# A state-space and convolution decoder layer on eight cores: splitting weights seven steps ahead, B blocks first, banks emptied at once, the last LayerNorm on three engines, states stored by pairs

## What was changed

- The rounding and the two subtractions of a split step are issued up to seven steps ahead of it (LEAD), as far as the four high buffers allow, instead of at it. The first slab keeps a lead of 0.
- The four blocks of the first B slab come at once behind the block of dt; seven light blocks follow, and the rest of them is mixed with the first x slab. The stages of dt move to earlier steps, and the input state is loaded behind seven more blocks of weights.
- A split slab's banks are emptied one step after its last step, and its convolution follows two steps a tile.
- TensorE makes 8 matmuls on zeros before its first step.
- The last tiles of both LayerNorms are summed by small matmuls against 1/2048 instead of by reductions on VectorE. In the last LayerNorm the mean is subtracted while ScalarE takes the root, VectorE scales 10 tiles of 16 to the end, and ScalarE does scale and bias of the other 6; the output is stored in two parts.
- The new states are stored by pairs of groups between the loads (eight stores of 512 KB instead of two of 2048 KB at the end).

```diff
+LEAD = 7
+WARM = 8
...
 RUNS = (
-    (B_SLAB, (("c", 0), ("c", 1))),
-    (X_SLAB, (("z", 0), ("gate", 0))),
+    (B_SLAB, ()),
+    (X_SLAB, (("c", 0), ("c", 1), ("z", 0), ("gate", 0))),
...
     _light = [b for part in _parts for b in _slabs(*part)]
+    if _i == X_SLAB:
+        BLOCKS.extend(_light[:7])
+        _light = _light[7:]
     for _n, _b in enumerate(_split):
         BLOCKS.append(_b)
...
+ROUND_AT = {}
+for _k, _s in enumerate(SPLIT_STEPS[1:], 1):
+    _lead = LEAD if _s > LAST["slab", SPLIT_SLABS[0]] else 0
+    ROUND_AT.setdefault(max(_s - _lead, SPLIT_STEPS[max(_k - HIGHS, 0)] + 1), []).append(_s)
...
-    x_to_back=2, dt_bias=2, dt_exponentials=3, dt_ratio=3, dt_series=3, dt_series_end=6, dt_steps=6, fold_rows=10,
-    conv_rows=7, dt_turned=10, dt_per_token=12, dt_sums=14, decay_to_end=16, dt_per_channel=18,
+    x_to_back=2, dt_bias=2, dt_exponentials=3, dt_ratio=3, dt_series=3, dt_series_end=4, dt_steps=5, fold_rows=9,
+    conv_rows=6, dt_turned=7, dt_per_token=8, dt_sums=8, decay_to_end=9, dt_per_channel=9,
...
+LAST_STAGES = (*NORM_STAGES[:5], ("act", "y_scale"))
...
+STATE_AT = next(offset for _, name, _, offset in GROUP_STAGES if name == "gate_y")
+STORES_BEHIND = {}
+for _pair in range(G // 2 - 1):
+    _step = anchors(SLAB_OF["z", X_SLAB + 2 * _pair + 1])["turn"] + STATE_AT
+    STORES_BEHIND.setdefault(LOAD_OF[_step + 1] + RING, []).append(_pair)
...
-        spread = 1 if begin["turn"] - begin["first"] < 10 else 2
         for t in range(WIDE // P):
-            put("act", begin["first"], "evacuate", n, t)
-            put("dve", begin["first"] + t * spread, "convolve", n, t)
-        put("pool", begin["first"], "save_rows", n)
+            put("act", begin["end"] + 1, "evacuate", n, t)
+            put("dve", begin["end"] + 2 + 2 * t, "convolve", n, t)
+        put("pool", begin["end"] + 3, "save_rows", n)
         if SLABS[n][1] >= B_SLAB:
-            put("act", begin["first"] + 4 * spread, "silu_b", n)
+            put("act", begin["end"] + 11, "silu_b", n)
...
-            put("act", summed + 5, "silu_c", i)
+            put("act", summed + 2, "silu_c", i)
...
+            def store_states(pair):
+                groups = slice(2 * pair, 2 * pair + 2)
+                sp.wait_ge(st_read, groups.stop)
+                sp.dma_start(O["ssm_p"][:, groups], ssm_out[:, groups]).then_inc(stored, 16)
+                sp.wait_ge(red_done, groups.stop)
+                sp.dma_start(O["ssm_s"][:, groups], state[:, groups]).then_inc(stored, 16)
...
+            for n in range(6, 13):
+                load(n)
             sp.dma_start(state, A["state"]).then_inc(st_in, 16)
-            for n in range(6, len(LOADS)):
+            for n in range(13, len(LOADS)):
                 load(n)
+                for pair in STORES_BEHIND.get(n, ()):
+                    store_states(pair)
                 if n == FFN_ROWS_BEHIND:
                     sp.wait_ge(branch_added, 4 * len(BATCHES))
                     sp.dma_start(ffn_in, A["ffn_rows"]).then_inc(ffn_loaded, 16)
-            sp.wait_ge(st_read, G)
-            sp.dma_start(O["ssm_p"], ssm_out).then_inc(stored, 16)
-            sp.wait_ge(ty_ready, G)
-            sp.dma_start(O["ssm_s"], state).then_inc(stored, 16)
+            store_states(G // 2 - 1)
...
-            sp.wait_ge(ln_dve, 4)
-            sp.wait_ge(ln_pool, 2)
-            sp.dma_start(O["y"], res).then_inc(stored, 16)
-            sp.wait_ge(stored, 8 * 16)
+            sp.wait_ge(ln_dve, 3)
+            sp.dma_start(O["y"][:, Y_PARTS[0]], res[:, Y_PARTS[0]]).then_inc(stored, 16)
+            sp.wait_ge(y_scaled, 1)
+            sp.dma_start(O["y"][:, Y_PARTS[1]], res[:, Y_PARTS[1]]).then_inc(stored, 16)
+            sp.wait_ge(stored, (G + 7) * 16)
...
             def ln_sums(n):
                 pe.wait_ge(ln_ssum, n + 1)
-                pe.matmul(ssd[:, P:P + 2 * N], ones, lnr[:, 2:4].rearrange("p a i -> p (a i)"), start=True, stop=False)
+                pe.wait_ge(mean_ready, 1)
+                for h in range(0, P, HALF):
+                    for bank, row in ((ssd, 2), (grp[0], 3)):
+                        pe.matmul(bank[h:h + HALF, P:P + N], mean_of[:, h:h + HALF], lnr[:, row], start=True, stop=False)
+                pe.wait_ge(slab_summed, TURNS[SLAB_OF[("out", "down")[n], 3]] + 1)
+                for m in range(KT - 4, KT):
+                    for h in range(0, P, HALF):
+                        pe.matmul(ssd[h:h + HALF, P:P + N], mean_of[:, h:h + HALF], res[:, m], start=False, stop=m == KT - 1)
                 pe.wait_ge(ln_last_sum, n + 1)
-                pe.matmul(ssd[:, P:P + 2 * N], ones, lnr[:, 4:6].rearrange("p a i -> p (a i)"), start=False, stop=True
-                          ).then_inc(ln_sums_mm, 1)
+                for m in range(KT - 4, KT):
+                    for h in range(0, P, HALF):
+                        ins = pe.matmul(grp[0][h:h + HALF, P:P + N], mean_of[:, h:h + HALF], lsq[:, m], start=False,
+                                        stop=m == KT - 1)
+                ins.then_inc(ln_sums_mm, 1)
...
+            pe.wait_ge(idle_clear, 1)
+            for _ in range(WARM):
+                pe.matmul(turned[:, :], slab_sb[:, 1, 0:P], slab_sb[:, 0], start=True, stop=True)
...
+            def y_scale(n):
+                act.wait_ge(y_rest, 1)
+                c = C_LN + 2 * KT * n
+                for m in range(Y_PARTS[1].start, Y_PARTS[1].stop):
+                    ins = act.activation(res[:, m], res[:, m], ACT.Identity, bias=par[:, c + KT + m:c + KT + m + 1],
+                                         scale=par[:, c + m:c + m + 1])
+                ins.then_inc(y_scaled, 1)
...
-                if s < N_STEPS and SPLIT[s]:
-                    round_high(s)
+                for r in ROUND_AT.get(s, ()):
+                    round_high(r)
...
             def ln_last(n):
                 dve.wait_ge(slab_summed, TURNS[SLAB_OF[("out", "down")[n], 3]] + 1)
-                then(dve.tensor_tensor(lsq[:, LAST_TILES], res[:, LAST_TILES], res[:, LAST_TILES], ALU.mult))
-                dve.tensor_reduce(lnr[:, 4], res[:, LAST_TILES].rearrange("p m i -> p i m"), AX_X, ALU.add)
-                dve.tensor_reduce(lnr[:, 5], lsq[:, LAST_TILES].rearrange("p m i -> p i m"), AX_X, ALU.add
+                dve.tensor_tensor(lsq[:, LAST_TILES], res[:, LAST_TILES], res[:, LAST_TILES], ALU.mult
                                   ).then_inc(ln_last_sum, 1)
 
             def ln_variance(n):
                 dve.wait_ge(ln_sums_mm, n + 1)
-                then(dve.tensor_scalar(lnr[:, 6:8], ssd[:, P:P + 2 * N].rearrange("p (a i) -> p a i", a=2), 1.0 / D_MODEL,
-                                       None, ALU.mult))
+                then(dve.tensor_copy(lnr[:, 6], ssd[:, P:P + N]))
                 then(dve.tensor_tensor(lnr[:, 8], lnr[:, 6], lnr[:, 6], ALU.mult))
-                dve.scalar_tensor_tensor(out=lnr[:, 9], in0=lnr[:, 7], scalar=EPS, in1=lnr[:, 8], op0=ALU.add,
+                dve.scalar_tensor_tensor(out=lnr[:, 9], in0=grp[0][:, P:P + N], scalar=EPS, in1=lnr[:, 8], op0=ALU.add,
                                          op1=ALU.subtract).then_inc(ln_var, 1)
+                if n == 1:
+                    then(dve.tensor_tensor(res, res, per_token(lnr[:, 6], KT), ALU.subtract))
+
+            def y_scale():
+                dve.wait_ge(ln_sd, 2)
+                dve.reciprocal(lnr[:, 11], lnr[:, 10]).then_inc(ln_rstd, 1)
+                dve.wait_ge(ln_rstd, 2)
+                mine, theirs = Y_PARTS
+                dve.tensor_tensor(res[:, theirs], res[:, theirs], per_token(lnr[:, 11], KT - mine.stop), ALU.mult
+                                  ).then_inc(y_rest, 1)
+                then(dve.tensor_tensor(res[:, mine], res[:, mine], per_token(lnr[:, 11], mine.stop), ALU.mult))
+                then(dve.tensor_tensor(res[:, mine], res[:, mine], ln_columns(1, 0)[:, mine], ALU.mult))
+                dve.tensor_tensor(res[:, mine], res[:, mine], ln_columns(1, 1)[:, mine], ALU.add).then_inc(ln_dve, 1)
...
-                if s < N_STEPS and SPLIT[s]:
-                    low_part(s)
+                for r in ROUND_AT.get(s, ()):
+                    low_part(r)
...
```

More of the change, by code:

```diff
@@ L252 @@
                ("pool", "ln_scale"))
+LAST_STAGES = (*NORM_STAGES[:5], ("act", "y_scale"))
 AFTER_NORM = dict(
+    y_scale=3,
     sum=1, ln_shift=0, ln_first_total=2, ln_first_mean=2, ln_first_centre=3, residual=6, ln_first_square=6,
@@ L332, in plan @@
             ln = 0 if kind == "out" else 1
-            for engine, name in NORM_STAGES:
+            for engine, name in NORM_STAGES if ln == 0 else LAST_STAGES:
                 put(engine, e + AFTER_NORM[name], name, ln)
@@ L368, in bass_hybrid_layer @@
         place[0] = max(place[0], at_valid + (4 * T + 31) // 32 * 32)
+        mean_of = sb("ones_by_channels", [P])
         ident, low, ones, select = (con[:, k:k + P] for k in (K_ID, K_LOW, K_ONE, K_SEL))
@@ L506, in bass_hybrid_layer @@
```

(38 more changed lines are left out.)

## What the kernel has to compute

```python
def layer(x, s_ssm, s_conv, s_pool, s_ffn, start_pos, lw):
    ...
    proj = x @ w_in
    z, xbc, dt_raw, pool_in, gate_raw = jnp.split(proj, IN_SPLITS, axis=-1)
    xbc, new_conv = causal_dwconv(xbc, s_conv, conv_w, conv_b)
    xbc = jax.nn.silu(xbc)
    xs, bm, cm = jnp.split(xbc, (D_INNER, D_INNER + N_GROUPS * D_STATE), axis=-1)
    ...
    dt = jax.nn.softplus(dt_raw.astype(jnp.float32) + dt_bias.astype(jnp.float32))
    a = -jnp.exp(a_log.astype(jnp.float32))
    y, new_ssm = ssd_scan(xs, dt, a, bm, cm, s_ssm)
    y = y + d_skip.astype(jnp.float32)[:, None] * xs.astype(jnp.float32)
    y = gated_rmsnorm(y.reshape(bsz, l, D_INNER), z, norm_w).astype(x.dtype)
    y_a = y @ w_br
    y_b, new_pool = pool_mix(pool_in, s_pool, start_pos, w_pool, pool_scale)
    g_a, g_b = jnp.split(jax.nn.sigmoid(gate_raw + b_gate), 2, axis=-1)
    mix = (g_a * y_a + g_b * y_b) @ w_out
    x1 = layer_norm(ALPHA * x + mix, ln1_g, ln1_b)
    h, new_ffn = causal_dwconv(x1 @ w_up, s_ffn, fconv_w, fconv_b)
    hg, hv = jnp.split(h, 2, axis=-1)
    x2 = layer_norm(ALPHA * x1 + (jax.nn.silu(hg) * hv) @ w_down, ln2_g, ln2_b)
    return x2, new_ssm.astype(x.dtype), new_conv, new_pool, new_ffn
```

## The kernel as it stood

| what | value |
|---|---|
| median of 3 runs | 1061.31 us (1059.97 to 1113.07) |
| profiled execution, its own time | 1056.93 us |
| its span on the slowest core | 1054.8 us |
| TensorE busy | 842.4 us (80%) |
| VectorE, ScalarE, GpSimd busy | 290.1, 236.7, 294.6 us |
| DMA moved | 335.86 MB, mean 318 GB/s |
| chain that ended last | DMA 42%, PE 37%, POOL 6%, issue 5%, DVE 4%, ACT 4% |
| last split step (L684 to L686) | near 544 us |
| last weight block landed | near 1041 us |

### Its profile

One profiled execution on the slowest core, in us unless ns is written; L12 is line 12 of the kernel. 1 busy time (PEld: TensorE's weight loads), 2 busy tenths in 40 slices (PEclk: granted clock), 3 DMA queues, 4 the chain that ended last, 5 costly groups with the idle time before them and its releaser, 6 DMA issues.

```text
span 1054.8 us, 13687 instructions; the slowest of 8 cores (1045.6 to 1054.8 us)
## 1 busy us (share of the span) xinstructions
PE 842.4 (80%) x5622; PEld 440.6 (42%) x5622; DVE 290.1 (28%) x593; ACT 236.7 (22%) x376; POOL 294.6 (28%) x456
## 2 busy tenths in 40 slices
PE   5699899998998999999997966766666666666664
PEld 5476666666666666656662311211111111111111
DVE  5442425354615343433334403000000000000012
ACT  3133415242523342234242000100000000000000
POOL 1245243534423524254323001222322222300000
PEclk9999899999999999999998998999999999999998
DMA  8999779998898799998999999999999999999998
GB/s 270 339 345 316 247 260 311 327 297 272 288 330 252 261 325 312 323 345 278 321 322 296 343 346 338 341 343 344 334 341 344 343 330 349 344 339 327 334 338 323
DMA packets 47662, 335.86 MB, mean 318 GB/s; under 512 B 5296, under 2 KB 6384, under 8 KB 8048
## 3 DMA queue, kind: packets, MB, share of 16 engines
q1 hardware_dynamic: 47600, 334.98, 94.6%
HBM read 329.90 MB, written 5.06 MB: 318 GB/s over the span
## 4 chain that ended last, share of the span: by engine, by line
DMA 42%; PE 37%; POOL 6%; issue 5%; DVE 4%; ACT 4%; SPq 1%; ACTq 0%; POOLq 0%; DVEq 0%
DMA w_raw<-in_weights 42%; PE acc L673 16%; PE grp L684 6%; PE grp L685 6%; PE grp L686 6%; PE turned L705 1%; ACT w_high L837 1%; POOL state_c L1374 1%; POOL state_s L1372 1%; POOL x_dt_end L1351 1%; ACT x L869 1%; DVE w_low L983 1%; POOL state_add L1371 1%; POOL state_s L1369 1%; ACT conv_in L868 1%
## 5 line engine op out<-in xcount | busy, mean ns | idle before, releaser
L673 PE MATMUL acc<-w_raw,x 128*36 128x512 f32 (+1 forms) x704 | 171.4, 603 | 85.2 <-DMA w_raw<-in_weights 80.7
L684 PE MATMUL grp<-x_pack,w_high 128*128 128x258 f32 x640 | 192.3, 300 | 33.8 <-DVE w_low L983 21.6
L685 PE MATMUL grp<-x_pack,w_high 128*128 128x258 f32 x640 | 188.2, 294 | 0.0
L1303 POOL TENSOR_TENSOR w_low<-w_raw,w_high 128x384 fp32r<-128x384 f32 x81 | 115.5, 1443 | 255.7 <-ACT w_high L837 255.7
L686 PE MATMUL grp<-x_pack,w_low 128*128 128x258 f32 x640 | 186.2, 291 | 0.0
L673 PE MATMUL acc<-w_raw,x_back 128*50 128x512 f32 x704 | 162.1, 596 | 1.9 <-DMA w_raw<-in_weights 1.9
L684 PEld LDWEIGHTS grp<-x_pack,w_high 128*128 128x128 f32 x640 | 126.9, 198 | 64.7 <-DVE w_low L983 39.9
L686 PEld LDWEIGHTS grp<-x_pack,w_low 128*128 128x128 f32 x640 | 128.6, 201 | 0.0
L685 PEld LDWEIGHTS grp<-x_pack,w_high 128*128 128x128 f32 x640 | 127.8, 200 | 0.0
L673 PE MATMUL acc<-w_raw,hidden 128*36 128x512 f32 x344 | 86.2, 610 | 46.2 <-DMA w_raw<-in_weights 46.1
L673 PEld LDWEIGHTS acc<-w_raw,x 128*36 128x36 f32 x704 | 34.6, 115 | 202.1 <-DMA w_raw<-in_weights 149.8
(11 more groups left out here) (207 smaller groups left out, 695.4 us busy)
## 6 DMA issues: line engine op xcount, KB each, us to landing
w_raw<-in_weights SPq DMA_DIRECT2D x306, 1024.0 KB, 12.6
w_raw<-in_weights SPq DMA_DIRECT2D x3, 768.0 KB, 19.5
x_raw<-in_x SPq DMA_DIRECT2D x4, 516.0 KB, 9.9
state_s<-in_state SPq DMA_DIRECT2D x1, 2048.0 KB, 27.8
out_ssm_p<-state_p SPq DMA_DIRECT2D x1, 2048.0 KB, 22.1
out_ssm_s<-state_s SPq DMA_DIRECT2D x1, 2048.0 KB, 24.3
w_raw<-in_weights SPq DMA_DIRECT2D x2, 512.0 KB, 11.4
constants<-in_constants SPq DMA_DIRECT2D x1, 396.0 KB, 15.7
```

What stands on the lines that cost most here:

```text
L673: ins = pe.matmul(acc_of(n)[at:at + slab_tokens(n), 0:cols], standing(kind, i, k), raw[:, place_of(s), j * cols:(j + 1) * cols], start=k < ...
L684: pe.matmul(out, whi[:, SPLITS[s] % HIGHS, c], x_pack[:, k, 0, :], start=first, stop=False)
L685: pe.matmul(out, whi[:, SPLITS[s] % HIGHS, c], x_pack[:, k, 1, :], start=False, stop=False)
L1303: pool.tensor_tensor(wlo[:, place_of(s), part], raw[:, place_of(s), part], whi[:, SPLITS[s] % HIGHS, part].bitcast(F32), ALU.subtract).the ...
```

## On the chip

New time over old: 1.0053, so slower.

The changed kernel took 1066.8 us (median of 20 runs) where the kernel before took 1061.9 us beside it: ratio 1.0053, 95% interval 1.0032 to 1.0074. It is half a per cent slower. The forecast was 1037 us.

A forecast was written before the change was run, and what follows sets the result against it. TensorE was taken to bound the kernel up to 600 us, with the loads behind it, and DMA from 640 to 1020 us. Gains of 22 + 2 = 24 us gave 1037 us, range 1018 to 1056 in 8 cases of 10.

The forecast's parts named there:

- 32.5 us of waits: TensorE, 105 to 600 us: 21.6 us for VectorE's low halves, 1.4 us for GpSimd's, 9.5 us for emptying x banks.
- two thirds of it, 22 us: From 105 to 600 us: the part of 32.5 us counted as gain, because a faster TensorE meets the loads.
- strongest way to the other side: Early roundings wait for blocks not landed, holding up copies and sums TensorE needs; stores hold up loads: 1063 us.
- the sum: The whole predicted gain: 22 us from 105 to 600 us plus 2 us at the end, 24 us.
- the 4.2 MB counted: Stores of the states, about 12 us at 339 GB/s, moving from the end into 105 to 600 us.
- B blocks first wins little: Up to 105 us: the loads are already the limit and the same bytes come, so little is won.
- the end would lose 2 us: Scaling at the end, 1047.9 to 1051.9 us on VectorE: shared with ScalarE, two passes fewer, about 2 us shorter.

## Afterwards

### Why the prediction was wrong

The forecast was 24 us faster; the changed kernel was 5 us slower. The main cause: the change took away the waits that it aimed at, some 26 us on the slowest core, and put 39 us of new ones in their place, because ScalarE works through its steps in order. A rounding issued seven steps (three and a half blocks) ahead waits for a block that has not landed, and decays, copies and everything else of ScalarE stand behind it. Shortening the lead from seven steps to three, all else as changed, took the span from 1051.8 to 1031.5 us (before: 1051.9 to 1053.2 us), each a median over undisturbed cores, those with a granted clock of at least 0.96; with the states also stored at the end it was 1024.2 us, and the time 1029 us, 0.972 of the kernel before (0.970 to 0.974).

- That rounding ahead and emptying the banks at once would remove 32.5 us of waits: nearly right, 26.2 us went. The wait for VectorE's low halves went from 21.6 to 6.3 us, that for GpSimd's from 1.4 us to none, and that for the emptying of the x banks from 9.5 us to none.
- That two thirds of it, 22 us, would show in the time: this is the step that failed. It was a sum of waits that end, with nothing for those that begin. After the change TensorE waits 25.1 us for decays, 4.8 us for a copied slab, and 12.0 us instead of 3.0 us ahead of the turning of slabs, 39 us more in all; ScalarE's waits ahead of roundings for blocks grew from 42 to 192 us. The prediction did name this chain as its strongest way to the other side, with 1063 us, and gave a time within 2% of before, as it came, 0.42; but it left the chain out of the sum and let its range end at 1056 us. The rows had a warning: before the change the loads were already the limit up to 105 us and busy for 0.91 of the time up to 600 us, so a block wanted three and a half blocks early would often not be there. How much of the time this would cost could not be read from them.
- That a wait costs TensorE only its own length, as the sum took it: too little. During a wait of 7.1 us the granted clock fell to 0.50, its lower level, and it was still there over the first 3.6 us of work behind it. From 105 to 600 us the mean was 0.97 before, 0.96 in the changed kernel, and 0.99 with a lead of three steps, so the changed kernel won none of that back; 0.03 of 495 us is an estimate of up to 15 us.
- That the stores of the states only use up transfer time that is lost anyway: nearly right for the kernel before, where the stores alone between the loads cost 2 us of the span of undisturbed cores (1055.5 against 1053.2 us, ratio 1.001, 0.997 to 1.005), wrong for the changed one, where putting them back at the end took some 20 us from that span (1051.8 to 1032.0 us on different chips, whose spans of before agree within 1.3 us). Three of the four pairs moved, 3.1 MB, not the 4.2 MB counted; at 337 GB/s a pair would cost 3.1 us. But right behind each pair stand the loads of the next split blocks, and ScalarE's longest waits there were 12.6 to 13.9 us with the stores and 7.0 to 7.5 us without. TensorE's wait for the decays was 18.2 us with them and 4.5 us without, both on core 0. With the lead at three steps the same stores cost 7 us: some 12 of the 20 us were due to the long lead and the stores together, and whether the 7 us are the price of the bytes (9.3 us) stays open.
- That B blocks first wins little: it loses. From 27 to 60 us the DMA share fell from 0.99 to 0.83, as with four split blocks in a row the load queue stood up to 13.4 us for a slot that TensorE's split matmuls held (10.8 us before); with the B blocks mixed again, and the stages of dt at their old steps, the span of undisturbed cores fell by 8 us (1051.8 to 1043.4 us). That the loads were the limit there before should have been read as a reason not to put the slowest blocks first.
- That the end would lose 2 us: right, 2.5 us (11.9 to 9.4 us from the last weight's matmuls to the end), 1.6 of them in the scaling.
- A narrower form of the cause was tried and fell: keeping the seven steps but letting the decays go ahead of the roundings took the wait for the decays to nothing and left the time where it was (ratio 1.004, 0.999 to 1.008), because the waits ahead of the turning of slabs, which end 0.1 us behind ScalarE's copies, grew from 14 to 29 us on core 0. So it is ScalarE's order that is held up, not one stage. VectorE, whose subtractions were moved with the roundings, stood up to 14.2 us too; what that costs by itself was not tried.
- The rounding ahead as such is not at fault: with none at all and the rest of the change in place the kernel was slower than before (ratio 1.012, 1.005 to 1.018), with 43.6 us of waits for low halves. Why these doubled against the kernel before was not tried.

### What to carry to other kernels

A wait moved ahead in an in-order engine is still a wait: before work is issued n steps early, compare the lead with how far ahead its input really lands, and count every stage that queues behind it. A wait avoided can be worth more than its length, and a wait made can cost more, where the clock falls with it. A transfer that fits into lost transfer time on average can still be dear if it stands in the queue right ahead of a block that an engine waits for; here the end, behind the last load, was the better place. Where transfers are the limit, mix the slow blocks with the quick ones rather than putting the slow ones in a row.

### What the runs showed of the hardware

While the states are stored, the DMA engines stay busy but move less. First the changed kernel's slowest core in the ten microseconds behind a pair of stores of 512 KB each, then the same place in the kernel with the stores at the end (core 0; columns as in the earlier trace rows):

```profile
214.00:224.00 10.00, 9.29 (x66) 6.77 (x62) 0.32 (x2) 0.88 (x2) 0.00 (x0) 1.00 0.97 226
```

```profile
206.00:216.00 10.00, 9.96 (x68) 7.02 (x64) 1.28 (x4) 2.95 (x4) 0.28 (x1) 1.00 0.94 360
```

The pair, whose own bytes are 1.0 MB, left 2.3 MB to move in ten microseconds, its own among them, where 3.6 MB moved without it. That goes with the 5.6 us by which ScalarE's wait was longer, more than the 3.1 us that the bytes are worth at 337 GB/s. Why less is moved, the runs do not show; over fifteen such windows on five cores of the changed kernel it was 216 to 306 GB/s. The Trainium skill, page "DMA: Bandwidth & Descriptors", section "Queues, rings and completion order", says that descriptors are consumed in ring order on each DMA engine, though a later one may finish its write first; the trace agrees in that ScalarE's wait for the block behind the stores grew.

TensorE's granted clock was 0.50 of full speed, that is 1.2 of 2.4 GHz, from 228 to 234 us, in and behind the 7.1 us in which it waited for the decays; it had been 1.00 up to 226 us:

```profile
224.00:226.00 2.00, 0.00 (x0) 0.00 (x0) 0.00 (x0) 0.00 (x0) 0.00 (x0) 1.00 0.99 401
226.00:228.00 2.00, 0.00 (x0) 0.00 (x0) 0.00 (x0) 0.51 (x1) 0.00 (x0) 0.89 1.06 332
228.00:230.00 2.00, 0.00 (x0) 0.00 (x0) 0.82 (x1) 1.97 (x3) 1.37 (x1) 0.50 1.01 303
230.00:232.00 2.00, 1.60 (x8) 1.38 (x8) 0.27 (x1) 2.00 (x5) 0.49 (x2) 0.50 0.98 406
232.00:234.00 2.00, 2.00 (x21) 1.30 (x22) 1.97 (x3) 2.00 (x7) 2.00 (x3) 0.50 0.96 401
```

So this wait cost more than its own time. From 105 to 600 us the mean granted clock was 0.96 on this core; on core 0 it was 0.97, and 1.00 on core 0 of the kernel with the stores at the end.
